# Counting finished rows and diagonals by two on their semaphores

**Profile.** One profiled execution on the slowest core, in us unless ns is written; L12 is line 12 of the kernel. 1 busy time (PEld: TensorE's weight loads), 2 busy tenths in 40 slices (PEclk: granted clock), 3 DMA queues, 4 the chain that ended last, 5 costly groups with the idle time before them and its releaser, 6 DMA issues. The chain is left out here.

```text
span 1735.3 us, 17575 instructions
## 1 busy us (share of the span) xinstructions
PE 1339.2 (77%) x5274; PEld 762.5 (44%) x5274; DVE 1420.7 (82%) x3427; ACT 383.9 (22%) x933; POOL 1133.3 (65%) x1046
## 2 busy tenths in 40 slices
PE   6879689778898487877887858968888837765657
PEld 6667553345466253344554444435545412221213
DVE  7876999999778789998767899989787897687663
ACT  2422221313211221322121122223211112101000
POOL 2000776777765776477767777577767777777773
PEclk9869899989998789989998989999999969989899
DMA  7346999999999999899999999999999999999997
GB/s 235 134 146 209 380 403 368 408 405 351 407 403 400 402 406 397 318 339 361 389 392 402 403 406 405 393 363 354 407 399 399 409 410 409 409 410 409 409 410 316
DMA packets 204722, 640.90 MB, mean 369 GB/s; under 512 B 18602, under 2 KB 35860, under 8 KB 204628
## 3 DMA queue, kind: packets, MB, share of 16 engines
q0 software_dynamic: 147920, 538.25, 79.5%
q1 hardware_dynamic: 56172, 100.96, 16.2%
q10 hardware_dynamic: 536, 0.57, 0.1%
HBM read 638.65 MB, written 1.05 MB: 369 GB/s over the span
## 5 line engine op out<-in xcount | busy, mean ns | idle before, releaser
L614 POOL DMA_INDIRECT arena<-in_peer_u_dram,expert x512 | 558.0, 1090 | 351.5 <-DVE expert L1768 151.0
L614 POOL DMA_INDIRECT arena<-in_peer_v_dram,expert x512 | 565.7, 1105 | 217.2 <-issue 135.7
L2393 PE MATMUL bank<-arena,diag 128*128 128x512 f32 x768 | 435.0, 650 | 243.0 <-DMA arena<-in_peer_v_dram,expert 171.4
L1806 DVE SCALAR_TENSOR_TENSOR arena<-arena,normed 128x1024 f32<-128x1024 f32 x364 | 434.8, 1225 | 65.5 <-DMA arena<-in_peer_u_dram,expert 60.4
L2394 PE MATMUL bank<-arena,diag 128*128 128x512 f32 x768 | 419.1, 629 | 0.0
L2393 PEld LDWEIGHTS bank<-arena,diag 128*128 128x128 f32 x768 | 135.0, 201 | 454.6 <-issue 391.6
L2394 PEld LDWEIGHTS bank<-arena,diag 128*128 128x128 f32 x768 | 154.8, 202 | 201.1 <-issue 201.1
L1804 DVE SCALAR_TENSOR_TENSOR arena<-arena,bank 128x1024 f32<-128x1024 f32 x148 | 176.9, 1219 | 80.1 <-DMA arena<-in_peer_u_dram,expert 79.4
L1038 ACT ACTIVATE diag<-ident,weight 128x128 f32<-128x128 f32 x384 | 129.5, 391 | 214.1 <-DVE weight L1823 119.0
L1881 PE MATMUL bank<-h_cm,wring 128*128 128x128 f32 x1152 | 145.6, 289 | 28.2 <-DMA wring<-in_w_in_dram 10.2
L1881 PEld LDWEIGHTS bank<-h_cm,wring 128*128 128x128 f32 x1152 | 143.3, 205 | 40.1 <-issue 24.4
(11 more groups left out here) (443 smaller groups left out, 1553.0 us busy)
## 6 DMA issues: line engine op xcount, KB each, us to landing
wring<-in_w_in_dram SPq DMA_DIRECT2D x40, 1024.0 KB, 12.5
wring<-in_peer_w_q_dram SPq DMA_DIRECT2D x25, 1024.0 KB, 14.3
wring<-in_w_out_dram SPq DMA_DIRECT2D x16, 1024.0 KB, 9.2
arena<-in_peer_u_dram,expert POOLq DMA_INDIRECT x512, 12.2
arena<-in_peer_v_dram,expert POOLq DMA_INDIRECT x512, 13.6
arena<-in_peer_w_q_dram SPq DMA_DIRECT2D x7, 1024.0 KB, 10.9
wring<-in_w_in_dram SPq DMA_DIRECT2D x4, 512.0 KB, 15.3
x<-in_x_dram SPq DMA_DIRECT2D x2, 512.0 KB, 5.4
```

Source lines behind the costliest of these rows:

```text
L614: nc.gpsimd.indirect_dma_start(out=rows[g % RING], out_offset=None, in_=tables[kind], in_offset=bass.IndirectOffsetOnAxis(ap=expert[:, n % ...
L1806: ins = stt(row, row, 1.0, hb, ALU.mult, ALU.mult, accum_out=dots[:, slot:slot + 1])
L2393: mm(bank[6][:, :], d, row[:, 0:512], start=first, stop=end)
```

**Timings so far.**

| | before |
|---|---|
| median of 3 runs | 1739.89 us (1736.22 to 1740.92) |
| profiled execution, its own time | 1737.16 us |
| span of the profile | 1735.3 us |
| mean granted TensorE clock | 0.913 |
| VectorE busy | 1420.7 us, 82% |
| TensorE busy | 1339.2 us, 77% |
| GpSimd busy | 1133.3 us, 65% |
| ScalarE busy | 383.9 us, 22% |
| DMA | 640.90 MB, mean 369 GB/s |

**Computes.**

```python
def block_fn(hb):                                   # 128 tokens
    ...
    expert = jnp.take_along_axis(cand_i, best_pos, axis=-1)
    gate = jax.nn.softmax(best_s, axis=-1)
    u_sel = jnp.take(u_tab, expert, axis=0)
    act = gelu(jnp.einsum('thkd,td->thk', u_sel, hb))
    v_sel = jnp.take(v_tab, expert, axis=0)
    return jnp.einsum('thk,thkd->td', gate * act, v_sel)
```

**Patch.** Semaphores are raised by two at every second row (or diagonal) in place of by one at each. Where a partner would come too late for a waiter, the count is brought up to date at once: VectorE at the last row of a block of dot products and ahead of each of its V rows, ScalarE at the last diagonal of a block of 16 slots, and all at the last row of a unit. The waits keep their values.

```diff
+def signals(qs, every, always):
+    at, owed = {}, 0
+    for q in qs:
+        owed += 1
+        if owed == every or q in always or q == qs[-1]:
+            at[q], owed = owed, 0
+    return at
+
+DVE_AT = [q for q in range(ROWS) if ON_DVE[q]]
+DVE_SIGNALS = signals(DVE_AT, 2, [q for q, after in zip(DVE_AT, DVE_AT[1:]) if q in DOTS_AT or ORDER[after][0]])
+PE_SIGNALS = signals(PE_AT, 2, ())
+DIAG_SIGNALS = signals(PE_AT, 2, [q for q in PE_AT if q + 2 < ROWS and ORDER[q][1] // TOPK != ORDER[q + 2][1] // TOPK])
...
-                        A_(diag[:, p % DIAGS, :], ident[:, :], ACT.Copy, scale=weight[:, slot:slot + 1]).then_inc(s_diag, 1)
+                        ins = A_(diag[:, p % DIAGS, :], ident[:, :], ACT.Copy, scale=weight[:, slot:slot + 1])
+                        if r in DIAG_SIGNALS:
+                            ins.then_inc(s_diag, DIAG_SIGNALS[r])
...
-                        ins.then_inc(s_dve_used, 1)
+                        if q in DVE_SIGNALS:
+                            ins.then_inc(s_dve_used, DVE_SIGNALS[q])
...
-                    mm(bank[7][:, :], d, row[:, 512:1024], start=first, stop=end).then_inc(s_pe_used, 1)
+                    last = mm(bank[7][:, :], d, row[:, 512:1024], start=first, stop=end)
+                    if q in PE_SIGNALS:
+                        last.then_inc(s_pe_used, PE_SIGNALS[q])
```

**After the run.** Slower: a run takes 0.78% more time than it did.

| | before | after |
|---|---|---|
| median | 1740.57 us (1736.18 to 1744.98) | 1753.19 us (1749.97 to 1759.92) |
| ratio to before, 95% interval | | 1.0078 (1.0061 to 1.0095) |
| span of the profile | 1735.3 us | 1748.4 us |
| instructions in the profile | 17,575 | 17,840 |

The account below looks back on a forecast made before the run. The prediction took the DMA engines to bound the stream of 1,024 row gathers through 16 buffers. To 1740 us it added 6 us, an eighth of 46 us more waiting, for 1746 us, between 1733 and 1766 us.

Parts of the forecast that it names:

- forecast of a small loss: Whole kernel: 1740 + 6 = 1746 us; chance of slower by over 0.3% 0.45, within 0.3% 0.38, faster 0.17.
- The late release: First row of each pair frees its buffer one row of the same engine later, 1.2 to 1.3 us; 6 us at the end.
- the stalls: Where other engine work comes between gathers, 150 us at 356 GB/s lose 18 us of transfer; later releases add waiting there.
- the ring act as 15 buffers: For every second row the 16 gather buffers act like 15; of some 6.8 us left for use, 1.3 go.
- 46 us of added waiting: About half of the gathers' 74 waits for rows meet a first row: 37 x 1.25 = 46 us, most given back by the partner.
- an eighth of it at the end: Of the 46 us more waiting by gathers, an eighth reaches the kernel's end, an estimate: 6 us.
- the DMA queue absorbs the late release in the dense stretches: In dense gather stretches, such as 1200 to 1650 us at 405 GB/s, queued gathers absorb the later releases.
- no signal costs an engine time: No profile row shows a signal costing an engine time; a dot product takes 1225 ns, and that stays.
- the waits stay as they are: The change removes no arithmetic and no wait, only half of the signals.
- the late diagonals: Diagonals signalled late shorten ScalarE's lead over TensorE, which can add a little; no size given.

**Why the forecast of a small loss was right, and what it missed.**

The 0.78% has two causes: rows and diagonals are released late, and VectorE's waits move out of its instructions where these raise by two. With late release alone (all waits rounded up to the pair's end, signals by one) the kernel took 1747.37 us, 0.50% more (0.31 to 0.68). With the raise by two alone (at every row, no release late) it took 1746.36 us, 0.42% more (0.27 to 0.58). The change raises by two at only 296 of VectorE's 640 rows, so it should pay a part of the second; 0.78 - 0.50 = 0.28% is left for it, by difference.

**The late release: right in kind, its size by luck.** The prediction said that the first row of a pair frees its buffer one row late, so that the ring of 16 loses reach in the stalls, and put 6 us on it. With only the gathers waiting late the kernel took 0.32% more (0.19 to 0.45), and 0.0032 x 1740 = 5.6 us; with all waits late it took 0.50% more, 1747.37 us against 1739.03 us of the kernel before in the same runs, 8.3 us. The stall near 270 us shows the mechanism: before, gather 70 waited 8.92 us, after it was gather 68 that waited 8.98 us, so two rows fewer were under way. The prediction let the ring act as 15 buffers; in this stall it acts as 14.

**How it was worked out: wrong.** The prediction reached its 6 us by 46 us of added waiting (half of the gathers' 74 waits for used rows, 1.25 us each), most of it given back, and an eighth of it at the end, which it called an estimate. The gathers' waits for TensorE and for the dot products took 121.6 us before. They grew to 141.3 us with only the gathers late and hardly at all in the change (123.8 us), which lost more time. So the sum of the waits doesn't measure the loss. The stalls come sooner, and the median landing falls from 13.0 to 11.6 us: work that was queued ahead of a stall is missing.

**That the DMA queue absorbs the late release in the dense stretches: nearly, not wholly.** The prediction put the loss into the stalls, where other work of the engines comes between, and none into dense stretches like that from 1200 to 1650 us. There the rate fell only from 405 to 403 GB/s, but the same 256 gathers (640 to 896) took 353.0 us before and 357.3 us after, 4.3 us of the 15.5 us that the gathers lose over the run (the first starts 1.4 us earlier after the change, the last 14.1 us later). In the kernel whose TensorE and ScalarE alone raise by two, which took no longer than the one before, they took 352.9 us. These are single traces.

**That no signal costs an engine time and that the waits stay as they are: the step that failed.** The prediction let the change move nothing but the release of rows and diagonals. The engines' operations did keep their times, and the raise by two on TensorE and ScalarE was free (1.0001, 0.9989 to 1.0013). But on VectorE an instruction that raises by two carries no wait, so its wait moved into a semaphore instruction ahead of it: 265 instructions more, 239 of them on VectorE and 26 on ScalarE. With VectorE's rows alone raising by two, at each row, the kernel took 1748.14 us, 0.57% more (0.37 to 0.77). A row that landed while VectorE was idle started some 93 ns after its landing in place of 24 ns, and a row behind a two-operand operation of VectorE's own 91 ns after it in place of 34 ns. Splitting only the waits for landed rows, with raises by one, cost 0.19% (0.07 to 0.31).

The Trainium skill, "Advanced Engine Details and Errata", section "Sequencer Loop", says that an engine instruction is pushed into a queue and waits there for its semaphores, while a control instruction is executed in ucode. The trace fits that if a semaphore instruction is such a control instruction, which no run shows: with the wait in the row's own instruction the row starts 70 ns sooner. The Trainium skill, "Perfetto Trace Analysis", section "Identifying Dependency Chains", says that instructions waiting on several engines may have semaphore instructions put ahead of them; here the trace shows such instructions for a single wait too, where the instruction raises by two.

How these 60 to 70 ns become microseconds at the end was not followed row by row. In the kernel with VectorE's rows alone by two they are 82 x 57 + 28 x 77 ns = 6.8 us behind own operations and 119 x 70 ns = 8.3 us at the rows whose landing ended a wait of VectorE's, against 9.6 us measured. So they don't add up one to one: a part is lost on the way. The split at landed rows alone is 127 x 70 ns = 8.9 us by the same count and cost 0.19%, 3.3 us. Nor is it shown that the late diagonals cost the 0.50 - 0.32 = 0.18% that all late waits took beyond the gathers': this is a difference of two runs with overlapping intervals.

**What to carry to other kernels.**

Fewer signals are no saving where signals cost nothing, and a ring that is released in pairs enters every stall with less work queued; look at which gather stalls, and not only at the sum of the waits. On VectorE and ScalarE, raising by two can push an instruction's wait out into an instruction of its own: count the instructions of the two profiles before the times are explained. When two effects come in one edit, run each of them alone, the signal without the delay and the delay without the signal.

**What the runs showed of the hardware.**

On VectorE a wait in an instruction of its own lets the row start 93 ns after the data's landing, in the instruction itself 24 ns after (medians). When the wait was long fulfilled, the split cost next to nothing: dot products back to back follow each other at a median of 1146 ns either way. The signal itself is not later by two than by one: it stands in the trace 11 to 12 ns after the end of a VectorE row, 15 ns after a matmul and 9 ns after a diagonal, in the kernels before and after alike.
